# A trunk layer on eight cores: score matmuls with equal stationary blocks, and a new order of work around the recurrence

## The chip, the cores and the metric

The kernel runs on the 8 cores of one Trainium2 chip, with one program and different data on each core. There is no exchange between the cores. The metric is device time in microseconds (us) of the slowest core. Every core has a matrix engine (PE, with its own weight loader PEld), a vector engine (DVE), an activation engine (ACT), a general engine (POOL), and a queue engine (SP) that only issues transfers here. Each runs its own instructions in order. They meet at semaphores.

## The reference

One layer is applied to 1280 tokens per core (10 chunks of 128 tokens), with a model width of 1024:

```
h = rmsnorm(x, norm1_g) * (1 + scale1) + shift1            # adaLN: scale, shift, gate from silu(c) @ w_ada
zq, zf_fwd, zf_bwd, zi, zog, zpool, zga, zgb = split(h @ w_in)
o_a = hgrn2(zq, zf_fwd, zf_bwd, zi, zog)                   # 4 heads of 128, two directions
o_b = (windowed mean of zpool - zpool) @ pool_w * pool_scale      # 4 channel groups
merged = sigmoid(zga) * (o_a @ w_branch_a) + sigmoid(zgb) * (o_b @ w_branch_b)
x = x + gate1 * (merged @ w_out)
x = x + gate2 * ((silu(h2 @ w_g) * (h2 @ w_u)) @ w_ffn_out)       # h2: second norm of x
y = rmsnorm(x, final_g)                                    # and the final scan states
```

In each chunk of 128 tokens the recurrence is, per head and direction, with b the running sum of log f inside the chunk:

```
k = 1 - f;   scores[s, t] = sum_d q[t,d] k[s,d] exp(b[t,d] - b[s,d])   for s <= t  (s >= t backward)
o = scores^T v + (q exp(b)) S;   S_next = exp(b_last) S + (k exp(b_last - b))^T v
```

## The kernel before

`plan()` (L112) writes the order of all work out by hand as one list of items, `ORDER`. Every engine walks the same list and does its own share of each item, so moving an item moves it on every engine at once, and on the two engines that issue transfers as well (weights by POOL, everything else by SP). `psum_plan` deals the eight PSUM banks out in list order. In the recurrence part three small rings are in use: banks 0 and 1 ("u") serve transposes, scores, norm sums and state updates; banks 2 to 4 ("g") serve projections, pooling, merge gates and the adaLN blocks 4 to 9; banks 5 to 7 ("o") serve the head outputs. An item waits until the former tenant of its bank has been read.

**The items.** For head hh and token group tg (512, 512 and 256 tokens): `pf` projects both forget gates (two products of 8 matmuls each, L477), ACT applies the sigmoid into `SGt`. `gl` is the logarithm (ACT, L757), `pq` the query projection. `gs` is DVE's part of the gates: a sum over half chunks (L896) and a scan (L901, L909). `ge` is the rest of them for one direction: ACT makes two exponentials with small ones between (L771 to L785), DVE makes the keys `kT` (L916) and the queries `qT` (L922), POOL computes the small per-chunk factors (L1047 to L1060). `tr` transposes the keys (PE L551) into `ktok` (DVE L929 for the forward direction, ACT L793 for the backward one). `sc` makes the scores: for each chunk one matmul with the whole 128-key block as the stationary operand against the far 64 queries (L564), and one with the near 64 keys against the near 64 queries (L566); DVE then copies them under a triangular mask to `sct` (L938). `u` and `st` are the state updates (PE L577; DVE L955 to L962 writes `Xb`; POOL L1078 scales each into `sbf`). `end` is POOL's pass over the ten final states (L1087), which SP stores (L1126). `po` is the output of a head (L590 to L595) and waits for all its scores and all 18 `sbf`. `nm` sums its squares (L602), ACT turns the sum into a factor (L809, L812), `on` applies it (DVE L971, L975). `v`, `zog` and `zp` project values, output gate and pooling input.

**Pooling.** `p1` multiplies with a pooling map for group g out of `pstr`, DVE scales by `invb` into the single buffer `pmT` (L985), `p2` multiplies with pool_w, ACT writes `obT` (L818). SP loads the next map when `p1` of a group has been computed (L1109) and the next `invb` when DVE has read the one before (L1112).

**Merge.** `mg` (n, tg) computes two gates for output block n, `mb` both branch products (L648) and DVE the merged result (L995, L998). `wo` is the output projection (L657), `ff` and `fo` the FFN (L477, L672).

**Weights** go through slots. POOL issues the next block of a slot (L1031) as soon as the last matmul on the block before has been computed. Slot 2 (`ring2`) lies in the space of `xT`, as do `sct`, `sbf`, `pstr`, `pmT` and `invb`; so x is loaded twice, at the start and again once all of those are done with (L1104), which is at `("mb", 0, 0)` in the kernel before.

In the steady part the order of head hh+1's gate work against head hh is: state updates of hh with `pf` of hh+1 between them, `gl`, `end`, `pq`, `gs`, outputs `po` of hh, `ge` forward, one `nm`, two `zp`, `ge` backward, a third `zp` and another `nm`, then transposes and scores forward, transposes and scores backward, `on`, the last `nm`.

Of the kernel before, what the change touches and what calls it, by code (L numbers as in the profile page):

```python
# [105 lines left out]
def plan():  # L106
# [14 lines left out]
    p2 = [[("p2", g, tg) for tg in range(3)] for g in range(4)]  # L121
    for hh in range(3):
# [1142 lines left out]
```

## Time and profile before

| | us |
|---|---|
| median of 3 runs (775.39 to 781.18) | 776.13 |
| the profiled execution, its own time | 775.65 |
| its span on the slowest core, core 6 | 774.1 |
| spans of the eight cores | 758.8 to 774.1 |
| PE busy on core 6 | 642.9 (83%) |
| DVE / ACT / POOL busy on core 6 | 279.1 / 252.6 / 110.2 |

### The profile page before, as it was taken

To read this page: it belongs to the slowest core of one execution; us is meant where nothing else is said; L and a number is where in the kernel's file an instruction comes from. 1 tells how busy PE (TensorE), PEld (TensorE's weight loads), DVE (VectorE), ACT (ScalarE), POOL (GpSimd) and SP (SyncE) were. 2 spreads that over 40 slices of the span, in tenths; PEclk is the share of its full clock that TensorE was granted. 3 is DMA by queue.
4 is the path that set the end of the run, shared out by engine and by line. 5 is a ranking of instruction groups with operands and counts; after the bars stand their busy time and mean duration, and the time that the engine had idled before them with its cause. 6 is when DMAs were issued, how large, how long until landed. Compare 5 with 4: busy or idle time off the path is not lost.

```text
span 774.1 us, 11795 instructions; the slowest of 8 cores (758.8 to 774.1 us)
## 1 busy us (share of the span) xinstructions
PE 642.9 (83%) x3858; PEld 352.5 (46%) x3920; DVE 279.1 (36%) x478; ACT 252.6 (33%) x416; POOL 110.2 (14%) x185
## 2 busy tenths in 40 slices
PE   0044798968779667979999976999999999999995
PEld 0021344544445434435555443555555555444465
DVE  0005462375756552154344354412221212111434
ACT  0156752372826324302222466311111111112021
POOL 0000210562827143000000000000000000000000
PEclk9999998896959678899999998999999999999998
DMA  8894461530405654398366206454445332000203
GB/s 167 225 192 77 115 119 28 94 78 1 89 1 113 127 128 121 144 211 238 68 110 118 47 0 110 82 102 92 93 92 99 74 66 38 1 1 1 109 25 140
DMA packets 25514, 72.33 MB, mean 93 GB/s; under 512 B 3056, under 2 KB 12016, under 8 KB 21488
## 3 DMA queue, kind: packets, MB, share of 16 engines
q0 software_dynamic: 6912, 44.57, 31.8%
q1 hardware_dynamic: 18544, 27.01, 11.4%
q8 instruction: 34, 0.56, 0.3%
q14 instruction: 24, 0.20, 0.1%
HBM read 108.27 MB, written 7.86 MB: 150 GB/s over the span
## 4 chain that ended last, share of the span: by engine, by line
PE 71%; issue 7%; ACT 6%; DMA 6%; DVE 5%; SPq 3%; POOL 1%; DVEq 0%; ACTq 0%; POOLq 0%
PE ps L477 42%; PE ps L672 12%; PE ps L657 4%; PE ps L648 3%; SPq L1116 3%; DMA ring<-w_mrg 3%; PE ps L527 3%; ACT hT L723 2%; DVE ntmp L883 2%; PE ps L566 2%; PE ps L564 1%; DMA ring<-w_ada 1%; PE ps L491 1%; PE ps L515 1%; DMA pw<-poolw 1%
## 5 line engine op out<-in xcount | busy, mean ns | idle before, releaser
L477 PE MATMUL ps<-hT,ring 128*128 128x512 bf16 (+1 forms) x1784 | 348.3, 354 | 18.5 <-DMA ring<-w_mrg 8.4
L477 PEld LDWEIGHTS ps<-hT,ring 128*128 128x128 bf16 x1824 | 181.5, 100 | 178.5 <-issue 41.3
L1014 DVE TENSOR_TENSOR actT<-ps,silt 128x512 bf16<-128x512 f32 (+1 forms) x66 | 39.7, 603 | 146.8 <-PE ps L477 138.6
L841 ACT ACTIVATE silt<-ps 128x512 f32<-128x512 f32 (+1 forms) x66 | 34.6, 525 | 143.4 <-PE ps L477 142.9
L672 PE MATMUL ps<-actT,fow 128*128 128x512 bf16 (+1 forms) x390 | 71.7, 343 | 0.3
L1007 DVE SCALAR_TENSOR_TENSOR xT<-ps,modT,xT 128x512 f32<-128x512 f32 (+1 forms) x48 | 31.3, 661 | 94.7 <-PE ps L672 72.9
L707 ACT ACTIVATE sqb<-xT 128x512 bf16<-128x512 f32 (+1 forms) x48 | 25.8, 555 | 107.6 <-DVE xT L1007 73.9
L672 PEld LDWEIGHTS ps<-actT,fow 128*128 128x128 bf16 x396 | 38.7, 98 | 32.9
L491 PE MATMUL ps<-scT,ring 128*128 128x2 bf16 x384 | 11.9, 165 | 43.9 <-ACT scT L682 38.2
L657 PE MATMUL ps<-mergedT,ring 128*128 128x512 bf16 (+1 forms) x190 | 38.4, 364 | 0.2
L527 PE MATMUL ps<-ring,hT 128*128 128x512 bf16 x157 | 36.5, 390 | 1.1 <-issue 0.6
L883 DVE SCALAR_TENSOR_TENSOR ntmp<-xT,G,rstd 128x512 f32<-128x512 f32 (+1 forms) x48 | 29.8, 660 | 15.8 <-ACT hT L723 13.0
L1031 POOL DMA_DIRECT2D ring<-wffin x11 | 5.8, 528 | 195.7 <-PE ps L477 131.6
L1078 POOL TENSOR_SCALAR sbf<-Xb,eout,ein 128x128 bf16<-128x128 f32 x64 | 28.5, 455 | 32.2 <-DVE Xb L957 25.4
L491 PEld LDWEIGHTS ps<-scT,ring 128*128 128x128 bf16 x384 | 11.7, 99 | 46.5 <-issue 46.1
L723 ACT ACTIVATE hT<-ntmp,modT 128x512 bf16<-128x512 f32 (+1 forms) x48 | 29.4, 648 | 9.7 <-DVE ntmp L883 9.7
L1087 POOL TENSOR_SCALAR Xb<-Xb,eout 128x128 f32<-128x128 f32 x40 | 31.0, 793 | 0.7 <-POOL sbf L1078 0.5
L832 ACT ACTIVATE gateA<-ps 128x512 f32<-128x512 f32 (+1 forms) x24 | 12.5, 526 | 56.4 <-PE ps L477 56.4
L657 PEld LDWEIGHTS ps<-mergedT,ring 128*128 128x128 bf16 x192 | 19.6, 103 | 18.2 <-issue 2.5
L564 PE MATMUL ps<-qT,kT 128*128 128x64 bf16 x80 | 18.1, 226 | 9.2 <-ACT ktok L793 5.1
L832 ACT ACTIVATE gateB<-ps 128x512 f32<-128x512 f32 (+1 forms) x24 | 12.6, 526 | 38.0 <-PE ps L477 38.0
L527 PEld LDWEIGHTS ps<-ring,hT 128*128 128x128 bf16 x160 | 15.7, 100 | 19.5 <-issue 2.2
(118 smaller groups left out, 638.3 us busy)
## 6 DMA issues: line engine op xcount, KB each, us to landing
ring<-w_ada POOLq DMA_DIRECT2D x12, 1024.0 KB, 10.4
ring<-wffin POOLq DMA_DIRECT2D x11, 1024.0 KB, 8.0
xT<-x SPq DMA_DIRECT2D x8, 1024.0 KB, 18.5
ring<-w_mrg POOLq DMA_DIRECT2D x8, 768.0 KB, 8.7
fow<-wffout POOLq DMA_DIRECT2D x6, 704.0 KB, 10.8
y<-xT SPq DMA_DIRECT2D x8, 512.0 KB, 3.0
ring<-w_head POOLq DMA_DIRECT2D x4, 768.0 KB, 9.2
invb<-invc SPq DMA_DIRECT2D x4, 640.0 KB, 7.8
```

The source lines that it names most:

```text
L477: ins = pe.matmul(pt[:, 0:n], w[:, kc, :], hT[:, kc, t0:t0 + n], start=kc == 0, stop=kc == KC - 1)
L491: ins = pe.matmul(pt[:, 2 * j:2 * j + 2], wv[:, kc, j * 128:(j + 1) * 128], scT[:, :, kc], start=kc == 0, stop=kc == KC - 1)
L527: ins = pe.matmul(pt[:], hT[:, kc, i * 128:(i + 1) * 128], wv[:, kc, :], start=kc == 0, stop=kc == KC - 1)
L657: ins = pe.matmul(pt[:, 0:n], w[:, kc, (n2 % 4) * 128:(n2 % 4 + 1) * 128], mergedT[:, kc, t0:t0 + n], start=kc == 0, stop=kc == KC - 1)
L672: ins = pe.matmul(pt[:, 0:n], w[:, kc, :], actT[:, kc, t0:t0 + n], start=kc == 0, stop=kc == FC - 1)
L723: act.activation(hT[:, kc, t0:t0 + n], ntmp[:, kc % 2, 0:n], AF.Identity, bias=modT[:, 24 * layer + kc, g:g + 1], scale=1.0).then_inc(a_h, 1)
L841: act.activation(silt[:, N[it] % 2, 0:n], ps_of(it, 0)[:, 0:n], AF.Silu, bias=0.0, scale=1.0).then_inc(a_ff, 1)
L883: dve.scalar_tensor_tensor(ntmp[:, kc % 2, 0:n], xT[:, kc, t0:t0 + n], Gt[:, kc, g:g + 1], rstd[:, t0:t0 + n], ALU.mult, ALU.mult).then_in ...
L1007: dve.scalar_tensor_tensor(xT[:, n2, t0:t0 + n], ps_of(it, 0)[:, 0:n], modT[:, c0 + n2, g:g + 1], xT[:, n2, t0:t0 + n], ALU.mult, ALU.add) ...
L1014: dve.tensor_tensor(actT[:, j, t0:t0 + n], ps_of(it, 1)[:, 0:n], silt[:, N[it] % 2, 0:n], ALU.mult).then_inc(v_act, 1)
L1078: pool.tensor_scalar(sbf[:, dr, c, :], Xb[:, dr, cp, :], eout[:, dr, cp:cp + 1], ein[:, dr, c:c + 1], ALU.mult, ALU.mult).then_inc(p_sb, 1)
L1087: pool.tensor_scalar(Xb[:, dr, c, :], Xb[:, dr, c, :], eout[:, dr, c:c + 1], None, ALU.mult, ALU.bypass).then_inc(p_end, 1)
```

## The change

Four things change.

1. **Scores.** A zeroed buffer `kn` of 1280 + 64 columns holds, for each chunk, only the near half of the keys, with zeros on the other side. The near matmul takes 128 columns of it, near keys and zeros, as its stationary operand, so both matmuls of a chunk now have a stationary block of 128 x 128 and write all 128 rows of the bank. DVE fills `kn` with one strided copy of 128 x 640 per head and direction (`near_keys`): forward right after the forward queries, backward after the forward scores. The scores wait for it (`v_kn`). The masks shrink from 512 to 128 columns and are read broadcast over the chunks.
2. **Order in the heads.** The forward transposes and their copies come ahead of the backward gate work on DVE. ACT's copies of `zp` become an item of their own (`zc`), behind the backward gates. Between forward and backward scores now stand the three norm sums of the head before and the first projection `pf` (nx+1, 0), or the first merge gates in the last round. From head 2 on two instead of three `pf` items lie between the state updates.
3. **Order behind the last head.** Merge gates, pooling and adaLN blocks are dealt out differently, `mg` (1, 0) ahead of `p2` of the first group, `end` and `po` ahead of the second pooling group's end. adaLN block 8 goes to slot 2 instead of slot 1, so block `m1` follows `zp` directly in slot 1. `ada 9` goes ahead of the last `p2`. In `mb` the wait for `obT` stands only ahead of the second product.
4. **The second load of x** is issued at `("mb", 2, 2)` instead of `("mb", 0, 0)`.

```diff
-    mf = np.tile((s <= t).astype(np.uint16), (1, 4))
+    mf = (s <= t).astype(np.uint16)
...
-        order += [("u", hh, 0, 0), ("u", hh, 0, 1), ("st", hh, 0)] + on[1] + [("pf", nx, 0)]
+        order += [("u", hh, 0, 0), ("u", hh, 0, 1), ("st", hh, 0)] + on[1]
+        if hh == 0:
+            order.append(("pf", nx, 0))
+        else:
+            order.append(("pf", nx, 1))
         if hh == 2:
             order.append(("ada", 5))
...
-        order += [("gs", nx, 0), ("gs", nx, 1), ("po", hh, 0), ("po", hh, 1), ("ge", nx, 0), ("po", hh, 2), ("nm", hh, 0)]
-        order += zp[3 * hh:3 * hh + 2] + [("ge", nx, 1), zp[3 * hh + 2], ("nm", hh, 1)]
+        order += [("gs", nx, 0), ("gs", nx, 1), ("po", hh, 0), ("po", hh, 1), ("ge", nx, 0), ("po", hh, 2)]
         if hh == 2:
             order.append(("ada", 6))
-        order += [("tr", nx, 0, 0), ("tr", nx, 0, 1)] + [("sc", nx, tg, 0) for tg in range(3)]
-        order += [("tr", nx, 1, 0), ("tr", nx, 1, 1)] + [("sc", nx, tg, 1) for tg in range(3)]
-        order += [("on", hh, 0), ("nm", hh, 2)]
-    order += [zp[9], ("u", 3, 0, 0), ("u", 3, 0, 1), ("st", 3, 0), ("on", 2, 1), ("mg", 0, 0), ("u", 3, 1, 0), ("u", 3, 1, 1),
-              ("st", 3, 1), ("on", 2, 2)] + p1[0] + [("u", 3, 2, 0), ("u", 3, 2, 1), ("st", 3, 2)] + p2[0] + p1[1]
-    order += [("mg", 0, 1)] + p2[1] + [("ada", 7), ("mg", 0, 2), ("ada", 8), ("end", 3), ("po", 3, 0), ("po", 3, 1), ("nm", 3, 0),
-                                      ("po", 3, 2), ("nm", 3, 1), ("on", 3, 0)] + p1[2]
-    order += [("nm", 3, 2), ("on", 3, 1), ("on", 3, 2), ("mg", 1, 0)] + p2[2] + [("mg", 1, 1)] + p1[3]
-    order += [("mg", 1, 2)] + p2[3] + [("ada", 9)]
+        order += zp[3 * hh:3 * hh + 3]
+        order += [("tr", nx, 0, 0), ("tr", nx, 0, 1), ("ge", nx, 1)] + zc[3 * hh:3 * hh + 3]
+        order += [("sc", nx, tg, 0) for tg in range(3)] + [("nm", hh, tg) for tg in range(3)]
+        order.append(("pf", nx + 1, 0) if hh < 2 else mg[0][0])
+        order += [("tr", nx, 1, 0), ("tr", nx, 1, 1), ("on", hh, 0)] + [("sc", nx, tg, 1) for tg in range(3)]
+    order += [zp[9], zc[9], ("u", 3, 0, 0), ("u", 3, 0, 1), ("st", 3, 0), ("on", 2, 1), mg[0][1], ("u", 3, 1, 0), ("u", 3, 1, 1),
+              ("st", 3, 1), ("on", 2, 2), mg[0][2]] + p1[0] + [("u", 3, 2, 0), ("u", 3, 2, 1), ("st", 3, 2), mg[1][0]]
+    order += p2[0] + p1[1] + [("ada", 7), ("end", 3), ("po", 3, 0), ("po", 3, 1), ("po", 3, 2), mg[1][1]] + p2[1]
+    order += [("nm", 3, tg) for tg in range(3)] + p1[2] + [("on", 3, tg) for tg in range(3)] + [("ada", 8), mg[1][2]]
+    order += p2[2] + p1[3] + [("ada", 9)] + p2[3]
...
-        for b in range(5, 8):
+        for b in range(5, 9):
             add_block(("ada", b), w_ada_d[b], 2)
-        add_block(("ada", 8), w_ada_d[8], 1)
...
+                    pe.wait_ge(v_kn, 2 * hh + dr + 2)
...
-                        ins = pe.matmul(pt[on:on + HALF, o + on:o + on + HALF], kT[:, dr, near],
-                                        qT[:, hh % 2, dr, near], start=True, stop=True)
+                        z = i * 128 + (HALF if dr == 0 else 0)
+                        ins = pe.matmul(pt[:, o + on:o + on + HALF], kn[:, z:z + 128], qT[:, hh % 2, dr, near],
+                                        start=True, stop=True)
...
+            def near_keys(hh, dr):
+                dve.wait_ge(v_kd, 2 * hh + dr + 1)
+                half = kT[:, dr, :].rearrange("p (c t) -> p c t", t=CH)[:, :, dr * HALF:dr * HALF + HALF]
+                dve.tensor_copy(kn[:, 0:T].rearrange("p (c t) -> p c t", t=CH)[:, :, HALF:CH], half).then_inc(v_kn, 1)
...
+                    if dr == 0:
+                        if hh >= 1:
+                            dve.wait_ge(t_full, full(("sc", hh - 1, 2, 1), 0))
+                        near_keys(hh, 0)
+                elif kind == "tr" and it[2] == 1 and it[3] == 0:
+                    dve.wait_ge(t_full, full(("sc", it[1], 2, 0), 0))
+                    near_keys(it[1], 1)
...
-                elif it == ("mb", 0, 0):
-                    sp.wait_ge(t_full, max(full(("po", 3, 2), 0), full(("p2", 3, 2), 0), through[wb_of[("ada", 7)]]))
+                elif it == ("mb", 2, 2):
+                    sp.wait_ge(t_full, max(full(("mb", 2, 2), 1), through[wb_of[("ada", 8)]]))
```

## Rows read from the trace of the kernel before

**Rows 1.** The cores: span and mean granted clock of the slowest.

```profile
core 6: 774.1 us, clock 0.935
```

**Rows 2.** Stretches of core 6: length, busy by engine, granted clock, DMA share, GB/s.

```profile
143.11:183.36 40.25, 31.75 (x221) 19.12 (x220) 24.29 (x41) 21.50 (x34) 23.32 (x38) 0.85 0.42 83
183.36:225.72 42.36, 33.95 (x214) 19.85 (x218) 27.26 (x46) 22.31 (x36) 23.50 (x34) 0.78 0.20 42
225.72:271.85 46.13, 38.13 (x284) 22.54 (x290) 28.53 (x49) 23.00 (x37) 20.67 (x35) 0.80 0.53 101
271.85:328.05 56.20, 42.14 (x334) 24.19 (x337) 18.42 (x44) 21.34 (x37) 15.92 (x30) 0.83 0.50 135
328.05:422.89 94.84, 89.83 (x540) 49.00 (x546) 42.63 (x75) 18.93 (x36) 5.33 (x10) 0.98 0.71 150
422.89:774.10 351.21, 330.90 (x1791) 179.12 (x1822) 100.13 (x165) 87.43 (x155) 10.02 (x19) 0.98 0.31 65
```

**Rows 3.** Waits of PE in total, times, longest.

```profile
PE ps L551 <- ACT rstd L809: 9.9, 3, 3.6
```

**Rows 4.** Timeline of PE, scores of head 0 and of head 2: start, duration.

```profile
120.13 0.19 PE L564 MATMUL ps<-qT,kT 128*128 128x64 bf16 x1 [1.04 <-DVE ktok L929]
120.40 0.20 PE L564 MATMUL ps<-qT,kT 128*128 128x64 bf16 x1
...
221.09 0.21 PE L564 MATMUL ps<-qT,kT 128*128 128x64 bf16 x1 [1.25 <-ACT ktok L793]
221.23 0.26 PE L566 MATMUL ps<-qT,kT 128*64 128x64 bf16 x1
...
224.30 0.23 PE L564 MATMUL ps<-qT,kT 128*128 128x64 bf16 x1
```

**Rows 5.** Timeline of PE, two neighbouring output matmuls of a head.

```profile
200.09 0.22 PE L590 MATMUL ps<-sct,vtok 128*128 128x128 bf16 x1
200.15 0.22 PE L591 MATMUL ps<-sct,vtok 128*128 128x128 bf16 x1
```

**Rows 6.** Timeline of DVE, gate work and scores of head 2.

```profile
199.49 0.82 DVE L896 TENSOR_REDUCE h0c<-LFt 128x10 f32<-128x640 f32 x1 [3.92 <-ACT LFt L757]
...
207.49 1.47 DVE L916 SCALAR_TENSOR_TENSOR kT<-SGt,LFt 128x1280 bf16<-128x1280 f32 x1
208.87 1.50 DVE L922 TENSOR_TENSOR qT<-q,BBt 128x1280 bf16<-128x1280 f32 x1
...
213.50 0.88 DVE L929 COPY ktok<-ps 128x1024 bf16<-128x1024 bf16 x2
216.13 0.69 DVE L938 CAST_PREDICATED sct<-mfm,ps 128x512 bf16<-128x512 uint16 x1 [1.75 <-PE ps L566]
```

**Rows 7.** Timeline of POOL in the same stretch.

```profile
195.90 8.07 POOL L1087 TENSOR_SCALAR Xb<-Xb,eout 128x128 f32<-128x128 f32 x10 [0.23 <-POOL sbf L1078]
...
204.58 0.22 POOL L1047 TENSOR_TENSOR lin<-h0c,fneg 128x10 f32<-128x10 f32 x1
```

**Rows 8.** The chain that ended last, behind the last head: start, length.

```profile
282.77 5.68 DMA invb<-invc
...
300.59 8.93 DMA ring<-w_mrg
...
328.66 12.43 DMA ring<-w_mrg
```

**Rows 9.** Timeline of PE, three blocks of merge gates behind the last head.

```profile
309.76 6.03 PE L477 MATMUL ps<-hT,ring 128*128 128x512 bf16 x16 [3.90 <-DMA ring<-w_mrg]
...
317.26 3.61 PE L477 MATMUL ps<-hT,ring 128*128 128x512 bf16 x15
...
341.33 5.30 PE L477 MATMUL ps<-hT,ring 128*128 128x512 bf16 x16 [4.47 <-DMA ring<-w_mrg]
```

**Rows 10.** Timeline of SP, the second load of x.

```profile
327.06 24.36 SPq L1104 DMA_DIRECT2D xT<-x  x6
```

**Rows 11.** The pooling maps' transfers, all three.

```profile
DMA to landing us min/median/max: 5.5/9.3/9.6
```

More of the change, by code:

```diff
@@ L121, in plan @@
     p2 = [[("p2", g, tg) for tg in range(3)] for g in range(4)]
+    zc = [("zc", i) for i in range(NT)]
+    mg = [[("mg", n_, tg) for tg in range(3)] for n_ in range(2)]
     for hh in range(3):
@@ L129, in plan @@
-        order += [("u", hh, 2, 0), ("u", hh, 2, 1), ("st", hh, 2), ("pf", nx, 2)]
+        order += [("u", hh, 1, 0), ("u", hh, 1, 1), ("st", hh, 1)] + on[2]
+        if hh == 0:
+            order.append(("pf", nx, 1))
+        else:
+            order.append(("pf", nx, 2))
+        order += [("u", hh, 2, 0), ("u", hh, 2, 1), ("st", hh, 2)]
+        if hh == 0:
+            order.append(("pf", nx, 2))
         order += [("gl", nx), ("end", hh)] + [("pq", nx, tg) for tg in range(3)]
-        order += [("gs", nx, 0), ("gs", nx, 1), ("po", hh, 0), ("po", hh, 1), ("ge", nx, 0), ("po", hh, 2), ("nm", hh, 0)]
@@ L274, in build_nc @@
         onesb = alloc("onesb", [128, 128], BF16)
-        mfm = alloc("mfm", [128, 512], U16)
-        mbm = alloc("mbm", [128, 512], U16)
+        mfm = alloc("mfm", [128, 128], U16)
+        mbm = alloc("mbm", [128, 128], U16)
+        kn = alloc("kn", [128, T + HALF], BF16)
         cT = alloc("cT", [128, 16], F32)
@@ L358, in build_nc @@
             sem("v_" + s) for s in ("set", "lbd", "om", "mod", "G", "nt", "v")]
-        v_ti, v_bb, v_kd, v_qq, v_kt, v_S = [sem("v_" + s) for s in ("ti", "bb", "kd", "qq", "kt", "S")]
+        v_ti, v_bb, v_kd, v_qq, v_kt, v_S, v_kn = [sem("v_" + s) for s in ("ti", "bb", "kd", "qq", "kt", "S", "kn")]
         v_sc, v_on, v_oa, v_pm, v_m, v_mg, v_act, v_res, v_fin = [
@@ L724, in _ @@
                                        bias=modT[:, 24 * layer + kc, g:g + 1], scale=1.0).then_inc(a_h, 1)
-                elif kind == "zp" or (kind == "v" and it[1] % 2 == 1):
-                    act.wait_ge(t_full, full(it, 0))
+                elif kind == "zc" or (kind == "v" and it[1] % 2 == 1):
+                    done = it if kind == "v" else ("zp", it[1])
+                    act.wait_ge(t_full, full(done, 0))
                     act.copy((vtok if kind == "v" else zpool)[:, it[1], :],
-                             ps_of(it, 0)[:]).then_inc(a_v if kind == "v" else a_zp, 1)
+                             ps_of(done, 0)[:]).then_inc(a_v if kind == "v" else a_zp, 1)
                 elif kind == "zog":
@@ L847, in _ @@
             dve.memset(onesb[:], 1.0)
+            def near_keys(hh, dr):
+                dve.wait_ge(v_kd, 2 * hh + dr + 1)
+                half = kT[:, dr, :].rearrange("p (c t) -> p c t", t=CH)[:, :, dr * HALF:dr * HALF + HALF]
+                dve.tensor_copy(kn[:, 0:T].rearrange("p (c t) -> p c t", t=CH)[:, :, HALF:CH], half).then_inc(v_kn, 1)
             dve.memset(LFt[:, :, 0:8], 0.0)
+            dve.memset(kn[:], 0.0).then_inc(v_kn, 1)
             dve.wait_ge(d_small, N_SMALL)
@@ L937, in _ @@
                     dve.wait_ge(t_full, full(it, 0))
-                    dve.copy_predicated(sct[:, dr, t0:t0 + n], (mfm if dr == 0 else mbm)[:, 0:n],
-                                        ps_of(it, 0)[:, 0:n]).then_inc(v_sc, 1)
+                    dve.copy_predicated(sct[:, dr, t0:t0 + n].rearrange("p (c t) -> p c t", t=CH),
+                                        (mfm if dr == 0 else mbm)[:].unsqueeze(1).broadcast_to([128, n // CH, CH]),
+                                        ps_of(it, 0)[:, 0:n].rearrange("p (c t) -> p c t", t=CH)).then_inc(v_sc, 1)
                 elif kind == "st":
```

10 lines of the change are left out of this document (5 added, 5 removed).

## The prediction

> **What bounds the kernel now.** I read the cores first: core 6 is the slowest, with 774.1 us [rows 1]. The profiled execution took 775.65 us, 1.55 us more than that span, and the median of the runs is 776.13 us, 0.5 above it. The sum below is made against 775.65; for the median I add the 0.5 again.
>
> Then the stretches [rows 2], cut at the starts of the four heads' state updates, of the first `mb` and of the first `wo`. The last one, 351.21 us, is not touched by the change. In the three heads (40.25, 42.36 and 46.13 us) and behind the last one (56.20) no engine is full: PE shows 32 to 42 us busy, but at a granted clock of 0.78 to 0.85; DVE, ACT and POOL are at half. That is a loop of dependences, not a full engine. The merge stretch (94.84) is PE work but for a wait.
>
> The loop of a head, from the timelines. Let U be the start of its state updates (183.36) and S the start of the gate sums: 199.49, U+16.1 [rows 6]. Forward keys start at S+8.0, forward queries end at S+10.9, then DVE makes the backward keys and queries, and only at 213.50 the copies of the forward transposes. PE, which has only two banks for all of this, stands still meanwhile: 3.6 us at most and 9.9 in three heads, put down to ACT's norm factors [rows 3]. Then come the scores. Their pairs are 0.36 us apart at half clock ((224.30 - 221.09) / 9) and 0.27 at full clock [rows 4], while neighbouring matmuls with equal full blocks are 0.06 apart [rows 5]. So ten pairs cost 3.6 or 2.8 us, and 20 matmuls of equal blocks with half the columns should need no more than 20 x 0.06 = 1.2. The next updates start at S+26.2.
>
> **The change, part by part.**
>
> *Scores.* Between 1.2 us and today's 2.8 to 3.6 for one direction I take 1.2, as the neighbour in rows 5 has the same stationary block. But with two banks the third group waits until DVE has copied the first, 0.69 us [rows 6], and so a direction lasts about 1.5 us. In head 0, where both directions stand among projections on a busy PE, that gives 2 x 1.3 = **2.7 us**. The Trainium skill (TensorE: Matmul & The Clock Gate, Back-to-back issue gap) has 81 ns for one matmul of 128 columns in a stream of weight loads and matmuls, where rows 5 show about 56; by the page a direction would need 1.6 us, and the sum would be some 0.2 us smaller. The added copy `near_keys` has 640 columns of two bytes: between 0.44 (half of the 0.88 that 1280 such columns take out of PSUM) and 0.75 us (half of a 1280-column product, 1.50) [rows 6]. I take 0.5, it is a copy. The broadcast mask I leave at 0.69. The bigger memset lies in the start, where DVE waits for its constants; smaller masks I cost at nothing, in a bundle of loads that ends with others.
>
> *Head 1, -0 us.* Nothing ahead of S changes here. After it: forward queries end S+10.9, `near_keys` 11.4, forward copies 12.3 (the scores can start at 11.9), backward keys 13.8, queries 15.3, then DVE can copy scores: 16.0, 16.7, 17.1. The norm sums need these banks and are done about 18.1. Now comes the inserted `pf`: 3.6 us warm, 6.0 cold [rows 9]; after a PE idle since S+12.5 I take 4.4, to 22.5. Its table load and sigmoids on ACT stand ahead of the backward copies, so backward scores start at 24.4 and updates at S+26.4. Before: S+26.5. All that the shorter scores and the lost 3.6 us wait give is spent on the `pf` that was put in; it is only then missing from the next head.
>
> *Heads 2 and 3.* One `pf` of 512 tokens less between U and S: 4.5 us with its half-cold start, so S = U+11.6. But POOL cannot follow. Its `end` pass runs 8.07 us from U+12.5, and the `lin` that the forward queries need comes behind it, at U+21.2 [rows 7]. The pass starts behind the last state update, which comes some 1.4 us earlier; `lin` is then at U+19.8, two small exponentials, a long one and the query product follow (3.4 us), and forward queries end at U+23.2 instead of U+27.0. So of 4.5 us **3.7** come through in head 2. Head 3 has the same, and its stretch is 3.8 us longer than head 2's because zp 9 and a norm sum run cold ahead of its updates [rows 2]; those now lie beside DVE's copies: 3.7 + 2.0 = **5.7 us**. The moved `zp` copies (ACT) and `on` (DVE) fall into time that both engines have.
>
> *Behind the last head, 56.2 us.* `mg` (0, 0) has left (it sits in head 3's gap): 3.6. `m1` is loaded behind zp 9 and not behind adaLN block 8: its wait of 3.9 goes [rows 9]. The rest of the new order, from U: pmT of group 0 is done at 9.9; its `invb` lands 5.7 later [rows 8], and p1 of group 1 is multiplied at 17 to 19; then block 7, `po`, `mg` (1, 1) to 25; p1 of group 2 27 to 29.5; its successor map is then loaded, 9.3 us or so [rows 11], so p1 of group 3 starts near 38.5 and ends 41.5; `ada 9`, p2, and `mb` at 43. Cold blocks cost 2.4 each (6.03 against 3.61 [rows 9]); I allow one: 45. That is **11 us** less. Block 8 in slot 2 may now only load behind block 7, at 20 to 30: as p1 of group 2 ends at 29.5, it is late by a microsecond at most, and that is in front of the map anyway. SP is not blocked by the final states' stores, which stand behind the `invb` of group 2.
>
> *Merge, 94.84 us.* Today `m2` is issued after block 9, at 328.66, lands 12.43 us later [rows 8] beside 5.2 MB of x (SP needs 24.36 us to issue it [rows 10]), and PE waits 4.5 and restarts cold, 5.30 for a block that takes 3.61 warm, 1.7 more [rows 9]. In the new order block 9 is ahead of the last p2 and x behind `mb` (2, 2). `m2` has about 10 us and, at the 8.93 of the load before it [rows 8], lands in time. Of the 6.2 us I take **5.8**. x now meets blocks 10 and `m5`; `m5` has the time of one merge block and an adaLN block, (94.84 - 4.5 - 1.7) / 8 x 1.2 = 13.3 us, against 12.4 for a load beside x. It just fits. x itself has over 55 us until `wo`.
>
> *Sum.* 2.7 + 0 + 3.7 + 5.7 + 11 + 5.8 = 28.9; 775.65 - 28.9 = 746.8. By the median 747.3, and as a core that was not hit by late loads may now be last I add 0.7: **748 us**.
>
> **The rivals.** (a) *The bound only moves.* POOL's pass starts no earlier (`end` waits for the DVE updates, among which `on` still stands), giving 2.3 a head, and transfers behind the last head take turns worse, saving 6 there and 4 in the merge. 2.7 + 0 + 2.3 + 2.3 + 6 + 4 = 17.3, 11.6 less than the sum: 760 us. For it: `lin` at 204.58 plus 2 us of exponentials was only some 2 us ahead of the query product at 208.87, so POOL binds as soon as the gates come earlier [rows 6, 7]. Against: the waits on `m1` and `m2` are whole waits of PE. (b) *Equal blocks do nothing* and score pairs stay at 0.27 to 0.36 us. The forward ones hide behind the backward keys; backward ones add 1.6 us in three heads, head 0 gains nothing: 748 + 2.7 + 4.8 = 755.5. Rows 4 and 5 speak against. (c) *Warm gaps.* The inserted work keeps PE at full clock, `pf` takes 3.6 instead of 4.4, no cold block behind the last head, maps land in 5.5: 3 x 0.8 + 2 + 4 = 8 less, 740 us. (d) *x hits `m5`*: two late loads of about 3 us: 753 or so. (e) *Slower: a cold PE.* The forward gap leaves PE with almost nothing from S+12 to S+18 in three heads, and now its scores are shorter too. If the granted clock of the heads and the tail fell from about 0.81 to under 0.6, blocks of 16 would go from 3.6 to 6.0 us. The four stretches hold about 24 such blocks; 15 more of them cold cost 36 us, eat the 28 and leave 784. From there it is slower. The clock was already 0.78 to 0.85 with longer score bursts, half of it cold [rows 2], and projections are now in the gaps, so I give it little. The same page of the Trainium skill (HAM oscillation) has a PE that falls back to 1.2 GHz on each wait as its own pattern of loss; rows 4 agree that scores ran at half clock behind a wait.
>
> **How the numbers follow.** Forecast 0.53, (a) 0.20, (b) 0.06, (c) 0.11, (d) 0.07, (e) 0.03. The range 739 to 762 holds the forecast, (b), (c), (d) and most of (a). One per cent, what a measurement of this kernel can tell, is at 768.4 and 783.9: all cases but (e) are below, with some of (a) running over: faster 0.91, same 0.06, slower 0.03.
>
> **What would show it.** Score matmuls 0.06 apart or less at full clock, a PE wait on DVE's `sct` inside each score item; head stretches near 40, 38.7 and 40.4 us; in heads 2 and 3 ACT's small exponentials waiting for POOL; behind the last head 45 us; no PE wait on `w_mrg`, and a merge stretch of 89. Wrong it would be by a clock under 0.75 in the heads, by a PE wait on `m5`, or by maps or `invb` landing over 10 us.

## The result, and the profile after

The changed kernel takes 771.95 us, the median of 11 runs (769.68 to 775.84); the kernel before took 776.58 on the same chip. The ratio is 0.9938, with a 95% interval of [0.9919, 0.9958]. The forecast was 748 (739 to 762). Some executions fall into a slower state, in which the cores of one half of the chip show a lower clock and take longer; the ratios, and the times in the table of the experiments, leave them out. The profiled run took 773.55 us. Its cores read now as follows, core 6 being the slowest of before [rows 1]:

```profile
core 0: 771.9 us, clock 0.943
...
core 6: 767.4 us, clock 0.944
```

These are the stretches of core 6, cut as in [rows 2]. The columns are window, length, busy time of PE, PEld, DVE, ACT and POOL, granted clock, DMA share, GB/s:

```profile
141.30:182.80 41.50, 31.03 (x235) 17.86 (x236) 25.01 (x44) 24.70 (x38) 21.54 (x38) 0.88 0.44 80
182.80:226.87 44.07, 29.53 (x214) 16.75 (x219) 27.10 (x48) 22.43 (x35) 24.66 (x34) 0.81 0.18 40
226.87:279.00 52.13, 35.98 (x284) 20.27 (x290) 27.86 (x50) 22.73 (x35) 21.80 (x35) 0.77 0.47 89
279.00:326.14 47.14, 35.61 (x318) 21.85 (x321) 18.10 (x47) 17.80 (x32) 16.34 (x31) 0.89 0.60 161
326.14:415.22 89.08, 88.20 (x539) 48.64 (x546) 42.20 (x72) 20.12 (x39) 4.77 (x10) 1.00 0.77 158
```

Against [rows 2] the core won 9.1 us behind the last head and 5.8 in the merge. In the three heads, where 9.4 were expected, it lost 1.3, 1.7 and 6.0 (40.25, 42.36 and 46.13 became 41.50, 44.07 and 52.13). Over all eight cores the medians read a little differently: 2.4, 1.8 and 6.0 us lost in the heads, 6.0 won behind the last head and 3.4 in the merge. PE is less busy in heads 2 and 3 than before, so the heads are still a loop of dependences; the order made it longer.

What went as forecast: inside a score item the matmuls now stand 0.03 us apart at full clock, half of the 0.06 of [rows 5] that the sum took, and the third group waits for DVE to empty a bank. PE of core 0, forward scores of head 1 (start, duration, line, output and inputs; in brackets the idle time before and who ended it):

```profile
168.13 0.19 PE L577 MATMUL ps<-qT,kT 128*128 128x64 bf16 x1 [1.86 <-DVE ktok L958]
168.16 0.19 PE L580 MATMUL ps<-qT,kn 128*128 128x64 bf16 x1
...
171.87 0.21 PE L577 MATMUL ps<-qT,kT 128*128 128x64 bf16 x1 [2.90 <-DVE sct L967]
```

Three things in the heads did not. They are named here; the experiments then price them.

**The gap between the directions.** PE and then ACT of core 0, end of head 1:

```profile
173.12 0.59 PE L616 MATMUL ps<-sqb,onesb 128*128 128x512 bf16 x1 [0.89 <-DVE sct L967]
...
174.30 6.02 PE L489 MATMUL ps<-hT,ring 128*128 128x512 bf16 x16
180.16 0.72 PE L563 MATMUL ps<-identb,kT 128*128 128x128 bf16 x10
182.41 0.19 PE L577 MATMUL ps<-qT,kT 128*128 128x64 bf16 x1 [1.54 <-ACT ktok L809]
...
173.04 0.60 ACT L825 ACTIVATE rstd<-ps 128x512 f32<-128x512 f32 x1 [4.36 <-PE ps L580]
...
175.93 0.42 ACT L828 ACTIVATE rstd<-rstd 128x256 f32<-128x256 f32 x1
177.95 1.28 ACT L760 ACT_TABLE_LOAD   x1 [1.60 <-PE ps L489]
179.24 0.60 ACT L760 ACTIVATE SGt<-ps 128x512 f32<-128x512 f32 x1
180.41 0.60 ACT L760 ACTIVATE SGt<-ps 128x512 f32<-128x512 f32 x1 [0.57 <-PE ps L489]
180.91 1.28 ACT L809 COPY ktok<-ps 128x1024 bf16<-128x1024 bf16 x2
```

The inserted projection takes 6.02 us here, as long as a block wholly at half clock [rows 9]; over the eight cores it takes 4.6 to 6.3 us in this head. Ahead of ACT's copies of the backward transposes now stand six norm passes (173.04 to 176.35), a table load and two sigmoids.

**POOL's pass over the final states.** POOL of core 0, the passes behind heads 0 and 1 and the gate work between; then ACT and DVE beside the second:

```profile
152.30 8.08 POOL L1117 TENSOR_SCALAR Xb<-Xb,eout 128x128 f32<-128x128 f32 x10 [0.23 <-POOL sbf L1108]
...
196.15 11.64 POOL L1117 TENSOR_SCALAR Xb<-Xb,eout 128x128 f32<-128x128 f32 x10 [0.23 <-POOL sbf L1108]
...
208.39 0.22 POOL L1077 TENSOR_TENSOR lin<-h0c,fneg 128x10 f32<-128x10 f32 x1
...
212.95 3.25 POOL L1099 TENSOR_SCALAR sbf<-s0t,ein 128x128 bf16<-128x128 f32 x1
216.19 0.59 POOL L1101 TENSOR_SCALAR sbf<-s0t,ein 128x128 bf16<-128x128 f32 x1
...
208.71 0.21 ACT L796 ACTIVATE ein<-lin 128x10 f32<-128x10 f32 x1 [6.23 <-POOL lin L1077]
...
197.82 2.83 DVE L923 TENSOR_TENSOR_SCAN BBt<-rmask,LFt 128x1280 f32<-128x1280 bf16 x1
...
201.82 2.83 DVE L931 TENSOR_TENSOR_SCAN BBt<-rmask,LFt 128x1280 f32<-128x1280 bf16 x1
...
210.49 1.49 DVE L944 TENSOR_TENSOR qT<-q,BBt 128x1280 bf16<-128x1280 f32 x1 [4.32 <-ACT BBt L801]
```

With the gates earlier the pass lies beside both of DVE's scans and its first key product (204.57 to 206.16), not beside one scan, and takes 11.64 us instead of 8.07 [rows 7]. Its ten operations, taken one by one, show where the time goes: seven take 0.6 us each, the two that meet a scan 3.17 and 2.87, the one that meets the product 1.60.

```profile
197.88 3.17 POOL L1117 TENSOR_SCALAR Xb<-Xb,eout 128x128 f32<-128x128 f32 x1
```

One later POOL operation of 0.59 us takes 3.25 when DVE runs two products of 1.48 us beside it. DVE loses little: 2.83 us for either scan, and 1.59 for the product that starts while a POOL operation runs, against 1.48 for the next one of its kind. The Trainium skill (SBUF — State Buffer, SBUF: two separate sides) says that DVE and GpSimd (POOL) share one pair of ports as an exclusive lock, that the instruction which starts first holds it to its end, and that a DVE instruction with two SBUF inputs takes part in this against a GpSimd one that reads SBUF. The rows agree: each time POOL's operation ends 0.4 to 0.5 us behind DVE's. The prediction did not use this rule.

**adaLN block 6.** DVE and PE of core 0, head 3:

```profile
256.23 1.49 DVE L944 TENSOR_TENSOR qT<-q,BBt 128x1280 bf16<-128x1280 f32 x1 [4.27 <-ACT BBt L801]
257.64 0.32 DVE L867 COPY kn<-kT 128x640 bf16<-128x640 bf16 x1
257.88 0.16 DVE L884 TENSOR_TENSOR modT<-ps,badaT 128x8 f32<-128x8 f32 x1
262.06 0.89 DVE L958 COPY ktok<-ps 128x1024 bf16<-128x1024 bf16 x2 [4.03 <-PE ps L563]
...
258.18 3.33 PE L539 MATMUL ps<-ring,hT 128*128 128x512 bf16 x8 [5.78 <-DVE modT L884]
```

In the new order the block's matmuls come ahead of `zp` on PE, and DVE's addition that empties their bank comes behind the late query product. PE idles 5.78 us, and the forward transposes stand behind `zp`.

### The profile page after: what moved, and what is told of

It is laid out like the page before. It is cut to its first block, busy times and chain, and to the rows that moved or that the text cites. A ratio compares the mean times of both kernels' runs of the same rounds, so it can differ in the third digit from the quotient of the medians.

```text
span 771.9 us, 11842 instructions; the slowest of 8 cores (762.1 to 771.9 us)
## 1 busy us (share of the span) xinstructions
PE 625.5 (81%) x3857; PEld 340.8 (44%) x3920; DVE 280.7 (36%) x487; ACT 253.5 (33%) x416; POOL 109.8 (14%) x185
## 4 chain that ended last, share of the span: by engine, by line
PE 72%; issue 6%; ACT 6%; DVE 5%; DMA 5%; SPq 3%; POOL 2%; DVEq 0%; ACTq 0%; POOLq 0%
PE ps L489 41%; PE ps L687 12%; PE ps L663 4%; PE ps L539 4%; PE ps L672 4%; SPq L1146 3%; ACT hT L738 2%; DVE ntmp L905 2%; DMA ring<-w_ada 1%; POOL Xb L1117 1%; DMA pstr<-poolM 1%; PE ps L637 1%; DMA ring<-w_mrg 1%; PE ps L527 1%; DMA pw<-poolw 1%
## 5 line engine op out<-in xcount | busy, mean ns | idle before, releaser
L1117 POOL TENSOR_SCALAR Xb<-Xb,eout 128x128 f32<-128x128 f32 x40 | 36.9, 941 | 0.7 <-POOL sbf L1108 0.7
L1108 POOL TENSOR_SCALAR sbf<-Xb,eout,ein 128x128 bf16<-128x128 f32 x64 | 28.8, 461 | 36.2 <-DVE Xb L987 31.0
L577 PE MATMUL ps<-qT,kT 128*128 128x64 bf16 x80 | 8.5, 200 | 29.1 <-DVE sct L967 12.1
```

What stands on the lines that cost most here:

```text
L1108: pool.tensor_scalar(sbf[:, dr, c, :], Xb[:, dr, cp, :], eout[:, dr, cp:cp + 1], ein[:, dr, c:c + 1], ALU.mult, ALU.mult).then_inc(p_sb, 1)
L1117: pool.tensor_scalar(Xb[:, dr, c, :], Xb[:, dr, c, :], eout[:, dr, c:c + 1], None, ALU.mult, ALU.bypass).then_inc(p_end, 1)
```

## The experiments

Each kernel ran beside the kernel before on one chip, but not all on the same chip, so the ratios are what compares them. The stretches are medians over the eight cores of one profiled run: heads 1, 2 and 3, behind the last head, merge. They are differences between the starts of the first state update of each head, of the first `mb` and of the first `wo`.

```
kernel                  us       ratio [interval]          stretches
before                 776.13    -                         40.2 42.3 46.0  53.0 92.4
changed                771.95    0.9938 [0.9919, 0.9958]   42.6 44.1 52.0  47.0 89.0
e4_scores_only         762.62    0.9826 [0.9794, 0.9858]   37.2 38.8 43.3  52.4 92.8
e5_old_heads           754.07    0.9725 [0.9695, 0.9755]   37.3 38.8 43.3  50.9 89.0
e12_early_transposes   750.84    0.9671 [0.9648, 0.9694]   35.9 38.2 41.6  51.2 88.9
e8_no_gap_item         758.83    0.9767 [0.9732, 0.9803]   38.1 41.2 45.1  49.7 88.9
e1_ada6_behind         765.81    0.9874 [0.9839, 0.9908]   42.1 44.2 47.7  48.1 89.0
e3_short_end           762.20    0.9832 [0.9796, 0.9868]   42.0 40.5 48.1  47.6 88.9
e2_gap_ahead           767.20    0.9880 [0.9836, 0.9925]   39.3 44.0 52.7  46.6 88.9
e6_end_late            761.25    0.9801 [0.9757, 0.9845]   42.5 40.1 42.5  53.1 88.9
e7_all                 758.96    0.9773 [0.9732, 0.9814]   39.1 37.8 42.2  54.7 88.9
e9_norms_between       760.45    0.9786 [0.9740, 0.9831]   39.0 41.6 45.3  51.0 88.9
e10_grouped            757.28    0.9743 [0.9703, 0.9783]   37.6 39.6 43.7  50.2 88.9
e11_x_early            754.27    0.9700 [0.9664, 0.9736]   37.2 38.8 43.4  51.0 88.9
```

### The parts by themselves

**e4_scores_only**: the order of the kernel before, and equal stationary blocks.

```diff
 # plan(): as before, each zp followed by its copy zc
+                    pe.wait_ge(v_kn, 2 * hh + dr + 2)
-                        ins = pe.matmul(pt[on:on + HALF, o + on:o + on + HALF], kT[:, dr, near],
+                        ins = pe.matmul(pt[:, o + on:o + on + HALF], kn[:, z:z + 128], qT[:, hh % 2, dr, near],
```

> The order, the weight slots and the place of the x load of the kernel before; only the scores with equal stationary blocks, with their copy of the near keys and the small masks. Theory H (the new order in the heads costs, the scores do not): the head stretches fall to about 37 to 40, 39 to 41 and 43 to 45 us from 40.2, 42.3 and 46.0, since both score bursts lie on the path there, and the time is 4 to 10 us under the kernel before. Rival K (the equal blocks with their copy and their wait are what lengthens the heads): head stretches at or over 40.2, 42.3 and 46.0, time equal to the kernel before or above.

Measured 762.6 us, 13.5 below the kernel before by the ratio, where 4 to 10 were expected: the scores alone are worth 1.7%, with 3.0, 3.5 and 2.7 us in heads 1 to 3. In head 0 the time from the first transpose to the first state update falls from 24.6 to 21.1 us in the median of the cores. Theory H holds, rival K does not. Here both directions stand in series, so both shortenings count.

**e5_old_heads**: e4 with the new order behind the last head, the new slots and the late load of x; `mg` (0, 0) heads that part.

```diff
-    order += [zp[9], zc[9], ("u", 3, 0, 0), ..., ("on", 2, 1), ("mg", 0, 0), ("u", 3, 1, 0), ...
+    order += [zp[9], zc[9], ("u", 3, 0, 0), ..., ("on", 2, 1), mg[0][0], mg[0][1], ("u", 3, 1, 0), ...
 # and the rest of the changed kernel's order from here on
```

> Equal blocks, and of the new order only what comes behind the last head, with the slots and the later x load; the heads keep the order of the kernel before. Theory H: the stretch behind the last head is about 48 to 51 us (the merge gates (0, 0) are back in it), the merge stretch 89, heads as in the run with the scores alone, so the time is 10 to 18 us under the kernel before and clearly under the changed kernel. Rival K: head stretches as in the changed kernel (42.2, 43.8, 52.0), time at best that of the changed kernel.

Measured 754.07 us, 21 below the kernel before by the ratio, where 10 to 18 were expected, and 16.5 below the changed kernel: what the new order costs lies in the heads. Against e4 the last two stretches give 1.5 and 3.9 us in the median.

**e11_x_early**: e5 with x loaded at the first merge item.

```diff
-                elif it == ("mb", 2, 2):
-                    sp.wait_ge(t_full, max(full(("mb", 2, 2), 1), through[wb_of[("ada", 8)]]))
+                elif it == ("mb", 0, 0):
+                    sp.wait_ge(t_full, max(full(("po", 3, 2), 0), full(("p2", 3, 2), 0), through[wb_of[("ada", 8)]]))
```

> e5_old_heads with the second load of x issued at the first merge item again, where the kernel before has it. Theory of the prediction (beside x the next merge block lands over 12 us after its issue and PE waits for it and restarts cold): a PE wait on w_mrg or w_ada of 2 to 6 us in the merge, stretch 91 to 95 instead of 89.1, 756 to 760 us. Rival (adaLN block 9 ahead of the last p2 already frees slot 0 early enough, and the place of x is worth nothing): merge stays at 89 to 89.5, 753.5 to 755 us.

The rival holds. SP issues x beside the first merge blocks:

```profile
308.19 22.82 SPq L1123 DMA_DIRECT2D xT<-x  x6
```

and still no merge block waits for its weights; the stretch is 88.9 us. That leaves the place of adaLN block 9 for the wait of [rows 9]: block `m2` is loaded into slot 3 behind it, and block 9 is now done ahead of the last `p2`. (The expectation above says slot 0; both blocks are in slot 3.) No run moves block 9 alone. The new place of x is worth nothing that shows.

**e10_grouped**: e5 with the old near block of 64 columns, far matmuls first, then near ones.

```diff
-                    for i in range(t0 // 128, (t0 + n) // 128):
+                    for i, step in [(i, s_) for s_ in (0, 1) for i in range(t0 // 128, (t0 + n) // 128)]:
+                        if step == 0:     # far matmul, 128 columns of kT
+                        else:             # near matmul, 64 columns of kT, pt[on:on + HALF, ...]
```

> e5_old_heads, but the near score matmuls have their old stationary block of 64 columns again, and inside an item all far matmuls (128 columns) come first, then all near ones (64), so that the block's shape changes once or twice in an item and not at every matmul. near_keys still runs and is still waited for. Theory (what cost 0.135 us a matmul was the change of shape from one matmul to the next): spacing near 0.03 to 0.06 us inside a group, with 0.1 to 0.2 more at the change, head stretches within 0.5 us of e5, 753 to 757 us. Rival (a 64-column block by itself is slow, whatever stands beside it): near matmuls over 0.1 us apart, 0.8 to 1.5 us more in each head and in front of them, 757 to 761 us.

PE of core 0, forward scores of head 1:

```profile
169.01 0.37 PE L567 MATMUL ps<-qT,kT 128*128 128x64 bf16 x4 [1.11 <-DVE ktok L948]
169.31 0.42 PE L570 MATMUL ps<-qT,kT 128*64 128x64 bf16 x4
169.67 0.39 PE L567 MATMUL ps<-qT,kT 128*128 128x64 bf16 x4
```

The clock counts here: this item ran at half clock (granted 0.50). From the first to the last group it goes at 0.08 us a matmul, where alternating shapes took 0.18 at half clock and 0.135 at full [rows 4], and equal blocks take 0.05 at half and 0.03 at full. Single starts part the two theories: inside a group the matmuls follow each other by 0.05 us, with blocks of 128 and of 64 columns alike, and only the one behind a change of shape comes 0.17 us after the last. So the old cost was the change of shape, and a block of 64 columns is not slow by itself. The time is 757.3 us. The interval does not part it from e5 (0.9743 and 0.9725), but the heads are 0.3, 0.8 and 0.4 us longer, which the changes of shape that are left would explain.

### The new order of the heads, piece by piece

**e12_early_transposes**: e5 with the forward transposes and their copies ahead of DVE's backward keys. With them the second norm sum moves ahead of `zp`, and the `zp` copies go behind the backward gates; adaLN block 6 stands ahead of the forward scores.

```diff
-        order += [..., ("po", hh, 2), ("nm", hh, 0)]
-        order += [zp[3 * hh], zc[3 * hh], zp[3 * hh + 1], zc[3 * hh + 1], ("ge", nx, 1), zp[3 * hh + 2], zc[3 * hh + 2], ("nm", hh, 1)]
+        order += [..., ("po", hh, 2), ("nm", hh, 0), ("nm", hh, 1)]
+        order += zp[3 * hh:3 * hh + 3] + [("tr", nx, 0, 0), ("tr", nx, 0, 1), ("ge", nx, 1)] + zc[3 * hh:3 * hh + 3]
```

> e5_old_heads (754.1 us; heads 37.3 / 38.8 / 43.3) with only the early forward transposes of the new head order: their copies come ahead of the backward keys on DVE, the two first norm sums stay ahead of them, where ACT takes their factors before the backward exponentials, the zp copies go behind these, adaLN block 6 stands ahead of the forward scores. No norm sums and no projection between the two directions. Theory (the early transposes are worth something by themselves; what cost was the rest: norm factors and a projection's sigmoid ahead of ACT's backward copies, and the end pass beside scans): forward scores start right behind the backward queries instead of 1.3 us later, the backward transposes about 1.5 us earlier, 1 to 1.7 us less in heads 1 and 2, head 3 within 1 us of e5, 749 to 752 us. Rival (DVE is the bound between the gate sums and the next state updates, and its work is the same in every order): within 0.5 us a head, 753 to 756 us.

It is the fastest kernel of this study: 750.84 us, 0.9671 [0.9648, 0.9694], 1.4, 0.6 and 1.7 us less in the heads than e5. The theory had the time right and the heads roughly: head 2 wins less than its 1 to 1.7, head 3 more than its 1. How much of it the moved norm sum and `zp` copies give, no run parts. DVE of core 0, head 2:

```profile
201.26 0.88 DVE L947 COPY ktok<-ps 128x1024 bf16<-128x1024 bf16 x2
202.06 1.48 DVE L927 SCALAR_TENSOR_TENSOR kT<-SGt,LFt 128x1280 bf16<-128x1280 f32 x1
203.45 1.49 DVE L933 TENSOR_TENSOR qT<-q,BBt 128x1280 bf16<-128x1280 f32 x1
204.87 1.28 DVE L956 CAST_PREDICATED sct<-mfm,ps 128x512 bf16<-128x512 uint16 x2
```

DVE goes from the backward queries straight to the forward scores, which PE made beside them.

**e9_norms_between**: e5 with only the norm sums moved into the gap.

```diff
-        order += [..., ("po", hh, 2), ("nm", hh, 0)]
+        order += [..., ("po", hh, 2)]
-        order += [("tr", nx, 0, 0), ("tr", nx, 0, 1)] + [("sc", nx, tg, 0) for tg in range(3)]
+        order += [("tr", nx, 0, 0), ("tr", nx, 0, 1)] + [("sc", nx, tg, 0) for tg in range(3)] + [("nm", hh, tg) for tg in range(3)]
```

> The kernel e5_old_heads (head order of before, equal score blocks, new order behind the last head; 754.1 us, head stretches 37.3 / 38.8 / 43.3) with one part of the new head order: all three norm sums between the forward and the backward scores. Theory (the 3.6 us wait of the forward transposes on the norm factors lies off the path, because DVE only copies these transposes after it has made the backward keys and queries): the wait L552 <- ACT rstd goes from the trace and the heads stay as they are, within 0.5 us a head, 753 to 756 us; the norm sums in the gap may even delay the backward transposes' bank by up to 1 us a head. Rival (the wait is on the path, as the prediction counted in head 1): 2 to 3.6 us less in each of three heads, 743 to 748 us.

Both expectations missed: the heads lose 1.7, 2.8 and 2.0 us. PE, DVE and ACT of core 0, head 2:

```profile
202.70 0.72 PE L552 MATMUL ps<-identb,kT 128*128 128x128 bf16 x10 [1.74 <-DVE kT L927]
208.09 0.21 PE L566 MATMUL ps<-qT,kT 128*128 128x64 bf16 x1 [4.67 <-DVE ktok L947]
...
213.33 1.37 PE L552 MATMUL ps<-identb,kT 128*128 128x128 bf16 x10 [0.83 <-ACT rstd L814]
...
206.95 0.88 DVE L947 COPY ktok<-ps 128x1024 bf16<-128x1024 bf16 x2
...
211.17 0.60 ACT L814 ACTIVATE rstd<-ps 128x512 f32<-128x512 f32 x1 [6.31 <-PE ps L605]
...
214.06 0.42 ACT L817 ACTIVATE rstd<-rstd 128x256 f32<-128x256 f32 x1
214.43 1.29 ACT L798 COPY ktok<-ps 128x1024 bf16<-128x1024 bf16 x2
```

The forward transposes no longer wait for a norm factor, as the theory said, and nothing is won by it: they are done at 203.4 and DVE copies them at 206.95, behind the backward queries. In this order the wait of 3.6 us in [rows 3] was off the path. New is ACT: idle for 6.31 us, then 3.3 us of norm passes with the backward copies behind them.

**e8_no_gap_item**: the changed kernel with block 6 behind `zc` and no projection in the gap; the three `pf` stand between the state updates. It differs from e12 in the norm sums, and `on` (hh, 0), being between the directions.

```diff
-        order.append(("pf", nx + 1, 0) if hh < 2 else mg[0][0])
```

> The changed kernel with block 6 behind the copies of zp, and with nothing put into the gap: pf (nx, 0) and merge gates (0, 0) stand where they stood before, all else of the new head order stays. Theory G (the inserted item is the loss: it runs cold, 6.0 us instead of 3.5, with a table load and two sigmoids ahead of ACT's copies of the backward keys, and it makes POOL late in the next head): head stretches fall from 42, 44.2 and 47.7 to 36 to 38, 38 to 40 and 42 to 44, time 748 to 756, level with the kernel that keeps the old heads. Rival (the norm sums and the two banks are what lengthens the heads): head stretches stay over 40, 42 and 46.

758.83 us, between theory G and its rival: the heads (38.1, 41.2, 45.1) and the time come out above the ranges of G, but the heads fall below the rival's 40, 42 and 46. Against e12 the norm sums and `on` cost 2.2, 3.0 and 3.5 us in the heads, as in e9. Against e1_ada6_behind the gap projection costs 4.0, 3.0 and 2.6 us and gives 1.6 back behind the last head. In heads 2 and 3 this price includes POOL's pass: 8.35 us here, 11.6 and 11.4 in e1.

**e1_ada6_behind**: the changed kernel with block 6 behind the `zc` items.

```diff
-        if hh == 2:
-            order.append(("ada", 6))
         order += zp[3 * hh:3 * hh + 3]
         order += [("tr", nx, 0, 0), ("tr", nx, 0, 1), ("ge", nx, 1)] + zc[3 * hh:3 * hh + 3]
+        if hh == 2:
+            order.append(("ada", 6))
```

> The changed kernel with adaLN block 6 behind the copies of zp instead of ahead of zp. Theory Q (DVE's small add of block 6 stands behind the forward queries in DVE's order, holds a g bank and with it the second and third zp and the forward transposes): the third head stretch falls from 52.0 by 3 to 5 us, the others stay. Rival (zp is not on the path, only POOL is): third stretch within 1 us of 52.0.

765.81 us; head 3 falls from 52.0 to 47.7, as theory Q said, and it is the only stretch that falls by much. Behind the last head 1.1 us come back.

**e2_gap_ahead**: e1 with `zc` ahead of the backward gates and the gap projection ahead of the forward scores.

```diff
-        order += [("tr", nx, 0, 0), ("tr", nx, 0, 1), ("ge", nx, 1)] + zc[3 * hh:3 * hh + 3]
+        order += [("tr", nx, 0, 0), ("tr", nx, 0, 1)] + zc[3 * hh:3 * hh + 3] + [("ge", nx, 1)]
+        order.append(("pf", nx + 1, 0) if hh < 2 else mg[0][0])
```

> As the run with block 6 behind zp, but the inserted projection stands ahead of the forward scores, right behind the forward transposes, with the copies of zp ahead of ACT's backward gates. PE is warm there and waits for DVE anyway. Theory G: the item costs nothing on the path of this head, first stretch 36 to 38 us; in heads 2 and 3 POOL's pass is then what binds: 38 to 41 and 42 to 45. Time 748 to 758. Rival (POOL alone is the loss): first stretch stays at 42.

767.2 us, so both expectations missed: head 1 is 2.8 us shorter than in e1, head 2 the same, head 3 5.0 longer. In head 3 the item in the gap is the first merge gates, and their weights are late. POOL issues them only behind its pass over the final states, and PE of core 0 waits:

```profile
233.01 11.34 POOL L1117 TENSOR_SCALAR Xb<-Xb,eout 128x128 f32<-128x128 f32 x10 [0.23 <-POOL sbf L1108]
244.29 0.58 POOL L1061 DMA_DIRECT2D ring<-w_mrg  x1
...
252.39 5.05 PE L489 MATMUL ps<-hT,ring 128*128 128x512 bf16 x16 [8.81 <-DMA ring<-w_mrg]
```

All eight cores show this wait, 7.8 to 9.4 us. In e1 the gates stand later, at 258.50 on core 0, and do not wait. So where the gap item stands matters, and so does what it needs.

### POOL's pass

**e3_short_end**: the changed kernel, but the pass scales 8 of each state's 128 columns; the other columns of the final states stay unscaled, so the third output is wrong.

```diff
-    pool.tensor_scalar(Xb[:, dr, c, :], Xb[:, dr, c, :], eout[:, dr, c:c + 1], None, ALU.mult,
+    pool.tensor_scalar(Xb[:, dr, c, 0:8], Xb[:, dr, c, 0:8], eout[:, dr, c:c + 1], None, ALU.mult,
```

> The changed kernel, but POOL's pass over the ten final states scales 8 of 128 columns, so the stored states are not fully scaled; the number of instructions stays. Theory P (POOL's pass holds up ACT's small exponentials and with them the forward queries in heads 2 and 3): ACT's wait of about 6 us before ein goes, head stretches 2 and 3 fall by 3 to 4.5 us each, head 1 stays, time 6 to 9 us under the changed kernel. Rival (the pass is beside the path, the gates bind otherwise): under 1 us per head.

762.20 us. Heads 2 and 3, where the pass lay beside two scans, are 3.6 and 3.9 us shorter, head 1 only 0.6, as theory P said. The pass still takes 5.45 us in head 2, and ACT's wait falls from 6.2 to 2.2 us and does not go.

**e6_end_late**: e1 with the pass behind the backward gates, and two `eout` buffers so that it may.

```diff
-        order += [("gl", nx), ("end", hh)] + [("pq", nx, tg) for tg in range(3)]
+        order += [("gl", nx)] + [("pq", nx, tg) for tg in range(3)]
-        order += [("tr", nx, 0, 0), ("tr", nx, 0, 1), ("ge", nx, 1)] + zc[3 * hh:3 * hh + 3]
+        order += [("tr", nx, 0, 0), ("tr", nx, 0, 1), ("ge", nx, 1), ("end", hh)] + zc[3 * hh:3 * hh + 3]
```

> As the run with block 6 behind zp, but POOL's pass over the final states comes behind the backward gates of the next head, with two buffers for its factors. Theory P: the pass no longer lies beside DVE's scans, so it takes 6 to 7.5 us instead of 11.5, ACT's small exponentials wait for nothing, head stretches 2 and 3 fall by 3 to 4 us as with the short pass, if the store of the states then doesn't hold up the state updates (they wait for it). Rival (the pass is slow for itself and not by the scans): it takes 11 us again in its new place.

**e7_all**: e2 and e6 together.

> All three together: projection ahead of the forward scores, block 6 behind, POOL's pass behind the backward gates. Theories G and P together: 36 to 38, 36 to 39 and 40 to 43 us for the heads, time 742 to 752, under the kernel that keeps the old heads (754.07). If the state store binds instead (pass, 5 us of transfer, then updates), heads stay at 40 or above.

e6 takes 761.25 us and e7 759.0, where 742 to 752 were expected of e7. POOL of e7, core 0, the passes behind heads 0 and 1:

```profile
163.79 8.25 POOL L1120 TENSOR_SCALAR Xb<-Xb,eout 128x128 f32<-128x128 f32 x10
...
205.12 6.00 POOL L1120 TENSOR_SCALAR Xb<-Xb,eout 128x128 f32<-128x128 f32 x10
```

The ten operations need 6.00 us where DVE only copies scores; beside one scan (8.08) or the two backward products (8.25) they take 8, beside two scans and a product 11.64. So the length follows the place. With the pass late, e6 wins 4.1 and 5.2 us in heads 2 and 3 over e1, and nothing in head 1, where POOL was not waited for. But the stretch behind the last head grows by 5 us in e6, and by 8 in e7 over e2: the last store of states is issued later, and DVE may write the next state only when it has landed. It waits 6.5 to 14.3 us for it on the cores of e6 and e7, longest on core 4 of e7:

```profile
269.14 0.35 DVE L988 SCALAR_TENSOR_TENSOR Xb<-s0t,ein,ps 128x128 f32<-128x128 f32 x1 [14.34 <-DMA st<-Xb]
```

## Why the prediction was wrong

Five kernels lie between the one before and the changed one, and each differs from its neighbour in one part. With the ratios times 776.1, in us, each step uncertain by some 3 to 4 (two half intervals of 0.002 to 0.004 together):

```
scores (e4)                                             -13.5
order behind the last head, slots, x (e5)                -7.8
early forward transposes (e12)                           -4.2
norm sums and on (hh, 0) between the directions (e8)     +7.5
projection between the directions (e1)                   +8.3
adaLN block 6 ahead of zp (changed kernel)               +5.0
sum                                                      -4.7
```

The projection's step holds POOL's longer pass: moving the pass (e6) gives back 4.1 and 5.2 us in heads 2 and 3. By the stretches the last step is 3.3 us: 4.3 in head 3, 1.1 won behind the last head. The order of addition matters too: the scores are priced in the old order only.

By the prediction's own steps:

- **Scores.** Right in kind, mis-sized. It expected 2.7 us in head 0 (its 2 x 1.3 is 2.6) and let the heads gain only through the loop. From the first transpose of head 0 to its first state update the changed kernel took 3.5 us less (24.6 to 21.2, medians of the cores); head 0 ends only 1.8 us earlier on core 6. In the median of the cores the first transposes came 3.6 us later in the profiled run than before, a delay from ahead of anything that the scores touch; e1 and e3, the same program up to there, do not have it. Alone, in the old order, equal blocks gave 13.5 us. What they are worth in the new order no run measures.
- **Head 1, -0 us.** Measured +1.3 on core 6, +2.4 in the median. On core 0 the gate sums start at 155.86; forward queries end at S+10.9 and `pf` begins at S+18.4, as written (10.9 and 18.1). The step that failed is `pf` at 4.4 us: it took 6.02 there (4.92 on core 6), and the updates came at S+28.8 instead of S+26.4. Behind it lies the larger error: the prediction paid for `pf` with the shorter scores and the lost 3.6 us wait of the transposes. e9 removes that wait and gains nothing, and without `pf` in the gap (e8 against e1) head 1 is 4.0 us shorter.
- **Heads 2 and 3, -3.7 and -5.7 us.** Measured +1.7 and +6.0. S came at U+12.0, near the U+11.6 forecast, so the `pf` that left did give its time. The step that failed is "POOL's `end` pass runs 8.07 us": it ran 11.64, `lin` was made at U+23.7 instead of U+19.8, forward queries ended at U+27.3 instead of U+23.2. e3 and e6 give that back. On top came the cold gap projection, 5.70 us in head 2.
- **adaLN block 6** was not priced at all. On PE it moved ahead of `zp`, and its DVE addition was then behind a product that waits for POOL: 4.3 us in head 3 (e1).
- **Behind the last head and merge, -11 and -5.8 us.** Near in size on core 6, -9.1 and -5.8, and the waits on `m1` and `m2` went. The stretch behind the last head has its waits on `invb` and on a map, and core 6 has none on `w_mrg` (core 0 has one of 0.7 us):

```profile
DVE pmT L1015 <- DMA invb<-invc: 13.5, 1, 13.5
PE ps L637 <- DMA pstr<-poolM: 2.5, 1, 2.5
```

  The step that failed is to read the gain from core 6. It had been hit hardest by late loads (56.20 and 94.84 where the medians of the cores were 53.0 and 92.4), so the medians fell by 6.0 and 3.4 only, and of the 6.0 some 3.6 is the block of merge gates that moved into head 3. That x would be what had kept `m2` late is not so either (e11). The metric is the slowest core, now core 0, 4.5 us behind core 6, where 0.7 were allowed.
- **Rival (a)**, the bound moves to POOL, was the right mechanism in heads 2 and 3, with `end` as its place. Its price, 11.6 us, was too small, because it took only the start of the pass as movable, not its length. **Rival (e)**, a cold PE (at half clock), came in one place only: the granted clock of the heads stayed at 0.77 to 0.88 on core 6, but the gap projections ran cold for the most part.

What stays open: the scores in the new order, the parts of e12, and why the profiled run of the changed kernel began late. Whether e12 would gain more with a late pass in some heads, or e2 with the weights of the merge gates issued sooner, was not tried.

## What to carry to other kernels

A wait in the table of waits is worth something only if what stands behind it is not late for another reason: look at who reads the waiting instruction's output, and when. Work put into a gap of one engine brings its followers along to the others; count them in the queue of the engine that the gap was waiting for (here ACT: norm passes, a table load and sigmoids ahead of two copies). A duration is not a constant when an instruction moves in time: ask what it will lie beside. And when a change bundles good and bad parts, build the chain of single parts: here 0.9938 held a 0.9671.

## What the runs showed of the hardware

- POOL's operations on SBUF stop while DVE runs scans or products with two SBUF inputs: 0.6 us alone, 1.60 beside one product, 2.87 to 3.17 beside a scan, 3.25 beside two products; ten of them 6.00 us undisturbed, 8.08 when one meets a scan, 11.64 when two meet a scan and one a product. DVE kept 2.83 to 2.92 us for a scan and lost some 0.1 us on a product that started while a POOL operation ran.
- Score matmuls of 64 moving columns: 0.03 us apart at full clock and 0.05 at half clock with equal stationary blocks of 128 columns; 0.135 and 0.18 when blocks of 128 and 64 columns alternate. At half clock a change of shape costs 0.17 us instead of 0.05, in either direction.
- A copy of 128 x 640 two-byte elements took 0.32 us on DVE, less than the 0.44 that the prediction had as its lower bound.
